# Attention heads: the place of one logarithm in ScalarE's order

### Which function is being tuned?

```python
def diff_attend(q, k, v, lam):
    ...
        s = jnp.einsum('bqhcd,bkhcd->bhcqk', qi, k).astype(jnp.float32) * (DIFF_DH ** -0.5)
        p = jax.nn.softmax(s, axis=-1)
        w = p[:, :, 0] - lam * p[:, :, 1]
        return jnp.einsum('bhqk,bkhv->bqhv', w.astype(v.dtype), v)
...
def diff_out(o, g_head, w_out, lam_init):
    B, T = o.shape[:2]
    o = rmsnorm(o, g_head) * (1.0 - lam_init)
    return o.reshape(B, T, DIFF_HEADS * DIFF_DV) @ w_out
```

### Which lines change?

The call `o_log(p - 1)` in ACT's `period` moves behind the two calls `exps(p, 1, 1)` and `exps(p, 1, 0)`. Nothing else in the source changes.

```diff
                 prompt_exps(p)
                 scaled(p, 0)
                 last_o_hi(p, 4, 5)
-                o_log(p - 1)
                 exps(p, 1, 1)
                 exps(p, 1, 0)
+                o_log(p - 1)
                 scaled(p, 4)
                 unit_read(p + 1, 0)
                 v_copy(p)
```

### What does the profiler show before the change?

One profiled execution on the slowest core, in us unless ns is written; L12 is line 12 of the kernel. 1 busy time (PEld: TensorE's weight loads), 2 busy tenths in 40 slices (PEclk: granted clock), 3 DMA queues, 4 the chain that ended last, 5 costly groups with the idle time before them and its releaser, 6 DMA issues.

```text
span 1701.9 us, 28364 instructions
## 1 busy us (share of the span) xinstructions
PE 1619.7 (95%) x10972; PEld 1521.5 (89%) x10972; DVE 1177.8 (69%) x2037; ACT 844.4 (50%) x1458; POOL 97.7 (6%) x147
## 2 busy tenths in 40 slices
PE   6999999997999999999999999999879999999997
PEld 4878878797899999999989999998779999999997
DVE  5437455678757757767767787787888578587775
ACT  4534535445424424434448777786555244253443
POOL 1111111100000000000010000000000000000000
PEclk9999999998999999999999999999999999999998
DMA  9544443531432422423332222213213223223222
GB/s 315 168 149 140 157 156 120 179 87 50 124 124 75 124 75 75 133 79 100 90 89 68 72 78 63 72 49 93 80 50 92 74 84 88 63 74 87 75 62 87
DMA packets 230394, 171.06 MB, mean 101 GB/s; under 512 B 10644, under 2 KB 210999, under 8 KB 230263
## 3 DMA queue, kind: packets, MB, share of 16 engines
q1 hardware_dynamic: 216182, 120.37, 24.6%
q0 software_dynamic: 14080, 48.90, 8.4%
HBM read 160.32 MB, written 4.72 MB: 97 GB/s over the span
## 4 chain that ended last, share of the span: by engine, by line
PE 80%; DVE 7%; DMA 5%; issue 3%; SPq 2%; ACT 2%; DVEq 0%; POOL 0%; ACTq 0%; POOLq 0%
PE acc L820 43%; PE acc L1199 20%; DMA ff_raw<-in_w_ffn_up_dram 4%; PE side L1199 3%; PE side L1367 2%; PE side L1412 1%; PE acc L1412 1%; DVE ff_sum L2680 1%; PE work L1341 1%; SPq L640 1%; SPq L587 1%; DVE x L2602 1%; DMA a_right<-in_w_ada_dram 1%; DVE w_lo L2668 1%; DVE gate_n L2777 1%
## 5 line engine op out<-in xcount | busy, mean ns | idle before, releaser
L820 PE MATMUL acc<-h_hi,w_hi 128*128 128x320 f32 x1006 | 243.1, 323 | 7.4 <-DVE h_lo L2293 2.2
L820 PE MATMUL acc<-h_lo,w_hi 128*128 128x320 f32 x1006 | 231.0, 311 | 0.0
L820 PE MATMUL acc<-h_hi,w_lo 128*128 128x320 f32 x1006 | 229.9, 310 | 0.0
L1199 PE MATMUL acc<-h_hi,w_hi 128*128 128x322 f32 x704 | 197.8, 317 | 9.3 <-issue 9.3
L820 PEld LDWEIGHTS acc<-h_hi,w_hi 128*128 128x128 f32 x1006 | 165.6, 190 | 32.8 <-issue 21.1
L2602 DVE SCALAR_TENSOR_TENSOR x<-acc,mods,x 128x320 f32<-128x320 f32 (+2 forms) x249 | 94.0, 434 | 140.5 <-PE acc L820 140.3
L1199 PE MATMUL acc<-ax_hi,ff_hi 128*128 128x322 f32 x528 | 168.0, 318 | 19.2 <-issue 12.2
L820 PE MATMUL acc<-hid_hi,ff_hi 128*128 128x320 f32 x704 | 161.8, 311 | 9.4 <-DVE ff_lo L2695 9.4
L820 PEld LDWEIGHTS acc<-h_lo,w_hi 128*128 128x128 f32 x1006 | 170.3, 190 | 0.0
L820 PEld LDWEIGHTS acc<-h_hi,w_lo 128*128 128x128 f32 x1006 | 170.1, 190 | 0.0
L1199 PE MATMUL acc<-h_lo,w_hi 128*128 128x322 f32 x528 | 166.5, 315 | 0.0
(11 more groups left out here) (445 smaller groups left out, 3484.8 us busy)
## 6 DMA issues: line engine op xcount, KB each, us to landing
a_raw<-in_w_ada_dram POOLq DMA_DIRECT2D x80, 512.0 KB, 6.3
ff_raw<-in_w_ffn_gate_dram SPq DMA_DIRECT2D x88, 256.0 KB, 3.4
ff_raw<-in_w_ffn_up_dram SPq DMA_DIRECT2D x88, 256.0 KB, 4.4
w_raw<-in_w_gla_in_dram SPq DMA_DIRECT2D x24, 512.0 KB, 3.8
ff_raw<-in_w_ffn_down_dram SPq DMA_DIRECT2D x32, 384.0 KB, 3.5
w_raw<-in_w_diff_qkv_dram SPq DMA_DIRECT2D x24, 512.0 KB, 3.9
ff_raw<-in_w_ffn_down_dram SPq DMA_DIRECT2D x32, 320.0 KB, 3.2
a_left<-in_w_ada_dram SPq DMA_DIRECT2D x8, 512.0 KB, 9.6
```

Of the source, the lines that this page charges most:

```text
L820: mm = pe.matmul(out[:, s, 0:HALF + s * more], w[:, k * P:(k + 1) * P], a(k)[:, s * HALF:(s + 1) * HALF + s * more], start=(k == 0 and n = ...
L1199: mm = pe.matmul(out, w[:, j * P:(j + 1) * P], x_part, start=(name in ("P1", "P7", "P2") and j == 0 and n == 0), stop=(j == JT - 1 and n = ...
```

### How fast was the old version?

| | |
|---|---|
| median of 3 runs | 1704.68 us (1702.09 to 1705.28) |
| profiled execution, its own time | 1704.14 us |
| its span | 1701.9 us |
| PE busy | 1619.7 us, 95% |
| DVE busy | 1177.8 us, 69% |
| ACT busy | 844.4 us, 50% |

### What was predicted before the run?

PE, busy throughout periods 1 to 6, was taken as the bound. Terms 2.5 (periods 1 to 6), 0.87 (period 7) and 0 (clock) made 3.4 us, so 1707.5, or 1708.0 us on the median's scale; range 1703.7 to 1711.5.

### Did it help?

New time over old: 1.0031, so close to no change.

| | before | changed |
|---|---|---|
| median of 13 runs | 1702.67 us (1699.74 to 1706.08) | 1707.98 us (1704.93 to 1714.78) |
| profiled execution's span | 1701.9 us | 1703.9 us |

The ratio is 1.0031 with a 95% interval of 1.0021 to 1.0041: the changed kernel is slower by 5.3 us (3.6 to 7.0). The three runs of before that were known at first had a median of 1704.68 us; over 13 runs it is 2.0 us lower. So the forecast of 1708.0 us met the new time to 0.02 us, but partly by luck: its difference, 3.4 us, lies just under the interval, and "same" had been given a little more chance than "slower".

The account below looks back on a forecast made before the run.

Parts of the forecast that it names:

- Instructions and loads: ACT: seven logarithms move; still two table loads of 1.28 us a period, one now in front of `o_exp`.
- ACT ahead of the load: Periods 1 to 6: exponentials 1.04 us earlier, worth nothing to PE; the query's 0.99 us idle time hides the later logarithm.
- The load in front of `o_exp`: Periods 1 to 6: `o_exp` 1.40 us late, 0.93 of it slack; 0.47 comes through, PE's unit 2 loses 0.33.
- 0.42 us a period by the second way: Late key read delays `combine(3,2)` 0.41 us, then DVE's queue and PE's last `values` product; 2.5 us over periods 1 to 6.
- Period 7, +0.87: Period 7: `out_add(7,0)` waits behind the later `scaled(7,4)`, so PE's output step starts 0.87 us later.
- The clock in period 7: Period 7: one low-clock episode again after PE's stalls, at the same cost; term 0, bounds -1.1 and +0.6 us.
- The sum: Whole kernel: 2.5 + 0.87 + 0 = 3.4 us slower, giving 1708.0 us on the median's scale.
- The signs: New trace: `combine(p,1)` idle over 1 us for ACT, PE's unit 2 load waiting about 0.3 us for DVE, periods 37.5 us.
- (a): Periods 1 to 6: DVE or ACT hide all the lateness, only period 7's +0.87 remains; 1705.5 us, chance 0.16.
- (b): Period 7: `out_add` doesn't hold PE, so its stall shrinks 1.20 us and low clock is spared; 1703.8 or 1701.3, chance 0.10.
- (c): Load back falls ahead of the query's `unit_read`, so PE's transposes wait 1.1 us a period; 1712.2 us, chance 0.10.
- (d): Loads vanish because one table serves logarithm and exponential; period 7 gains, -1.5 us, 1703.2 us, chance 0.04.

Follow-up runs that it names:

- e6: Changed kernel with the head norm's logarithm replaced by a copy, so no table load in the loop; ratio 0.9986 to the kernel before.
- e7: Kernel before with the head norm's logarithm replaced by a copy, so no table load in the loop; ratio 1.0000, median 1705.10 us.
- e3: Kernel before with two copies of `o_inv` onto itself ahead of `o_exp` in periods 1 to 6, no load moved; ratio 1.0012.
- e5: Changed kernel with DVE's `unit_scaled(p+1,1)` put ahead of `combine(p,1)`; ratio 1.0022 to the kernel before.
- e2: Kernel before with the logarithm moved in periods 1 to 6 alone, period 7 in its old order; ratio 1.0031.
- e11: The changed kernel timed again, on another chip; 1707.61 us against 1703.36 for the kernel before, ratio 1.0029.
- e8: Kernel before with period 7's logarithm moved behind `scaled(7,4)` and `v_copy`, right ahead of `o_exp`; DVE order kept; ratio 0.9994.
- e9: e4 plus, in period 7, DVE's `unit_lo(8,1)` moved earlier, into its wait for `h_hi`; ratio 0.9997 to the kernel before.
- e4: Kernel before with period 7's logarithm moved right ahead of `o_exp` and DVE's `out_add(7,0)` ahead of `combine(7,0)`; ratio 1.0001.
- e1: Kernel before with the logarithm moved in period 7 alone, periods 1 to 6 in the old order; ratio 1.0008.
- e12: e7 again on another chip: kernel before with a copy for the head norm's logarithm; 1701.88 us, ratio 0.9992.
- e10: e9 plus, in period 7, DVE's `o_variance` moved behind the minima of tile 1; 1701.52 against 1703.36 us before, ratio 0.9987.

### Why was the prediction right, and where it was off?

1. *Instructions and loads.* Right. Eight loads at `o_exp`, none at the exponentials.
2. *ACT ahead of the load.* Right: the exponentials start when the minima are there, and `v_copy` starts behind the query as before. That PE gains nothing from the earlier exponentials in periods 1 to 6 is shown by e6 and e7, where the exponentials start on their minima in both orders and a period takes 37.1 us.
3. *The load in front of `o_exp`: 1.40 us, 0.47 of it to PE's accumulator.* Right, and shown by dose in e3. PE's gap grew by 0.34 us (0.33 forecast).
4. *0.42 us a period by the second way.* Right: 37.50 to 37.54 in five of six periods. e5 shows that the second way alone carries the whole. The sixth, period 4, took 37.7 in the changed kernel, in e2 and in e11. DVE's `combine(4,0)` stands 0.29 us there for no reason that the profile names; it does so in the kernel before too, where the period takes 37.14 us, so it looks as if slack that hid it is used up, which no run tests. 2.70 us in all against 2.5.
5. *Period 7, +0.87.* Right for the start of the output step: from the mark to it 9.79 us before, 10.63 after, +0.84.
6. *The clock in period 7: "one such episode again, at the same cost".* Wrong. This term of the sum was put at 0, bounds -1.1 and +0.6; it is +1.3: 6.8 us at the low level and not 3.4, so that the engine works at half speed for 5.3 us behind 1157.68 instead of 2.2 behind 1155.72 (2.7 against 1.1 us lost; the later waits shrank by 0.2, and 0.1 is left over). The lower end of my bound was no time at the low level and the upper end 3.4 us of it, placed at its worst; more than 3.4 us I left out. The traces allow this account in full. Stretch 7 is the start of the output step behind the mark, half of the time at the low level behind that start, PE's later waits (each over 0.05 us), and a rest:

| run | output step starts | low level behind it | later waits | stretch 7 | rest |
|---|---|---|---|---|---|
| before | 9.79 | 2.21 | 0.88 | 35.43 | 23.7 |
| changed | 10.63 | 5.33 | 0.68 | 37.54 | 23.6 |
| e2 | 9.77 | 3.11 | 0.88 | 35.81 | 23.6 |
| e3 | 9.78 | 1.87 | 0.88 | 35.25 | 23.7 |
| e7 | 9.21 | 6.18 | 0.31 | 36.13 | 23.5 |
| e8 | 9.19 | 2.90 | 0.89 | 35.15 | 23.6 |
| e9 | 7.78 | 0 | 2.27 | 33.92 | 23.9 |

In all fourteen traces the rest lies between 23.5 and 23.9 us. So what counts is how much of the time at the low level falls behind the output step, and where it falls moved from trace to trace even with the same first stall of 2.86 us (before, e2, e3).

7. *The sum.* 3.4 forecast, 4.8 in the heads' traces, 5.3 (3.6 to 7.0) in the runs. The 1.4 us between forecast and traces are the clock's term and, for 0.2, period 4. The prediction's own upper end of 1710.0 isn't what its terms give: 6 x 0.55 + 0.87 + 0.6 is 4.8 us, or 1709.5, just what the heads came to. The absolute time was right by luck, since two errors cancelled: the median of the first three runs stood 2.0 us above that of thirteen, and the difference came out 1.9 us above the forecast.
8. *The signs.* Two read otherwise than forecast. `combine(3,1)` was to stand over 1 us for ACT and stands 0.28, as before: the late `o_exp` holds DVE earlier, at `o_newton` (1.28 us, L2255), and DVE's queue carries the lateness down. And the profile puts PE's 0.48 us to issue, not to DVE's key; that the key holds it is read from the 0.11 us between their times, and from e5, where the wait went with the order.

Of the rivals, (a) is refuted by the 37.5 us periods, (b) by its own sign, since the output step starts 0.84 us later and not sooner, and by e4: once `out_add` was early the step moved, until the weight's low part held it. (c) and (d) are refuted by the trace: no load under L2005, and one at L2113. The drain of 1380 ns beside a load, which the Trainium skill gives (ScalarE: Activation LUTs, section What ACT_TABLE_LOAD costs), isn't seen here: the load back takes 1.31 us from one activation's end to the next one's start.

### What carries over to other kernels?

In these traces a function table is loaded right ahead of the first activation that needs it, so moving one logarithm moved two loads: look for where the load back falls, and follow the in-order queue behind that place to the next wait that has no slack. When an engine is busy for the whole of a period, work taken from the others gains nothing (e6 and e7 have no loads in the loop and take the same 37.1 us), and work that comes late can cost: the price is lateness minus slack, worked out wait by wait. Where two waits lead in parallel from one late instruction, freeing one of them gave nothing (e5). At a stall of the matmul engine, price the clock as well: how much time at the low level falls on the work behind it was worth more here (1.3 us) than the stall's own change (0.84).

### What did the runs show of the hardware?

- The time at the low level in stretch 7 was 3.4 us in before, e2, e3, e4 and e8, 6.8 us in changed, e1, e5, e6, e7, e11 and e12, and none in e9 and e10. Equal stalls of 1.68 and 1.35 us were followed by 6.8 us in e6, e7 and e12 and by 3.4 in e8. What decides between them stays open.
- The same kernel on two chips (e7 and e12) had medians of 1705.10 and 1701.88 us, 3.2 apart, with heads alike to 0.01 us; the kernel before differed by 1.1 us between these chips. For differences of 1 us the sum of a stretch in the trace was the better measure: stretch 7 took 37.46 to 37.54 us in changed, e1, e5 and e11, and 36.11 to 36.13 in e6, e7 and e12, but 35.25 to 35.81 in before, e2 and e3, where the time at the low level lay at different places.
